# Gathers of values issued by SyncE instead of ScalarE, and two score slots for the last four units of the first mixer

## What was changed

- `load_values` moves from ScalarE's stream to SyncE's. Loads 5, 6, 8, 9 and 11 stand one unit earlier than before, loads 4, 7 and 10 three units later; load 3 stands at unit 76 and no longer at 70, load 2 at unit 64 as before.
- Load 0 is cut in two. Its first DMA (positions 0 to 2047) stands behind projection 47, when the value stores of the first four tiles have landed. Its second and load 1 stand behind projection 88, when all value stores have landed. Both stood behind ScalarE's eviction of projection 94.
- Units 60 to 63, the last four of mixer A, get lag 2 and alternate between both score slots. They stand behind the last projection in the list.
- Q 0 to 15 stand four units earlier: Q 0 behind unit 61 instead of 65, Q 15 behind unit 98 instead of 102. Q 16 to 47 stay.

Nothing is taken out of the computation, and the same bytes are moved.

```diff
-Q_AFTER = [NA + NUB * (k // 16) + 1 + 5 * (k % 16) // 2 for k in range(NQ)]
+Q_AFTER = [NA + NUB * (k // 16) + (1 if k >= 16 else -3) + 5 * (k % 16) // 2 for k in range(NQ)]
...
-        lag = 1 if u < NA else 2
+        lag = 1 if u < NA - 4 else 2
...
-            k = 0 if kind == "S" and i < NA else 6 - k
+            k = 0 if kind == "S" and i < NA - 4 else 6 - k
...
-            def load_values(k):
-
-                p, r = 4 + k // 3, (16, 1, 4)[k % 3]
-                if k >= 4:
-                    act.wait_ge(pv_mm, last_unit(k - 4) + 1)
-                elif k >= 2:
-                    act.wait_ge(proj_mm, NP)
...
-            loads = {last_unit(k - 4) + 4: k for k in range(4, 12)}
...
-                    if i == NP - 2:
-                        for k in range(4):
-                            act.wait_ge(vst_out[k], 16 * NTT)
-                        load_values(0)
-                        load_values(1)
...
-                    if i == NA:
-                        load_values(2)
-                    elif i == NA + 6:
-                        load_values(3)
-                    elif i in loads:
-                        load_values(loads[i])
...
+            def load_values(k, parts=range(8)):
+
+                p, r = 4 + k // 3, (16, 1, 4)[k % 3]
+                if k >= 4:
+                    sp.wait_ge(pv_mm, last_unit(k - 4) + 1)
+                elif k >= 2:
+                    sp.wait_ge(proj_mm, NP)
+                dst = vB[k % 4][:, 0:32 * 192].rearrange("p (b c) -> p b c", c=192)[:, :, 64:192]
+                if r == 1:
+                    sp.dma_start(out=dst, in_=v_r1[p - 4]).then_inc(vB_in[k % 4], 16)
+                else:
+                    src, per = (v_r16, 16) if r == 16 else (v_r4, 4)
+                    for n in parts:
+                        if n < 32 // per:
+                            sp.dma_start(out=dst[:, per * n:per * n + per, :], in_=src[p - 4, :, n, :, :]).then_inc(vB_in[k % 4], 16)
+
+            loads = {last_unit(k - 4) + (3, 7, 3)[k % 3]: k for k in range(4, 12)}
...
             for kind, i in SEQ:
+                if kind == "S" and i in loads:
+                    load_values(loads[i])
...
+                elif kind == "P" and i == NP // 2 - 1:
+                    for k in range(4):
+                        sp.wait_ge(vst_out[k], 16 * NTT // 2)
+                    load_values(0, [0])
+                elif kind == "P" and i == NP - 8:
+                    for k in range(4):
+                        sp.wait_ge(vst_out[k], 16 * NTT)
+                    load_values(0, [1])
+                    load_values(1)
                 elif kind == "P" and i in (NP - 6, NP - 1):
                     reload_x(NTT if i == NP - 6 else NTT + 1)
+                elif kind == "S" and i in (NA, NA + 12):
+                    load_values(2 if i == NA else 3)
```

## What the kernel has to compute

```python
proj = h @ w_in
qa, ka, va, qb, kb, vb = ...
oa = rms_norm(mixer_a(qa, ka, va, sinks_a), norm_a_g)
ob = rms_norm(mixer_b(qb, kb, vb), norm_b_g)
mix = jnp.concatenate([oa, ob], axis=-1) @ w_o
h = layer_norm(ALPHA * h + mix, ln1_g, ln1_b)
u = causal_dwconv(h @ w_up, conv_w, conv_b)
gate, val = u[..., :D_FF], u[..., D_FF:]
ff = (jax.nn.gelu(gate) * val) @ w_down
h = layer_norm(ALPHA * h + ff, ln2_g, ln2_b)
```

## The kernel as it stood

| | |
|---|---|
| median of three executions | 2011.47 us (2009.18 to 2016.6) |
| profiled execution | 2009.47 us |
| span of its slowest core (core 2) | 2007.6 us |
| spans of all cores | 1982.0 to 2007.6 us |
| TensorE matmuls busy, core 2 | 1661.4 us, 83% of the span |
| VectorE busy | 1284.9 us, 64% |
| ScalarE busy | 854.1 us, 43% |
| GpSimd busy | 604.0 us, 30% |
| SyncE's DMA queue | 186.78 MB, 27.4% of the DMA engines' time |
| ScalarE's DMA queue | 12.59 MB, 2.8% |

### Its profile

How to read it: one execution, slowest core, us unless ns; L and a number is a source line. 1 busy time by engine, 2 the same in 40 slices (tenths; PEclk the granted TensorE clock), 3 DMA queues, 4 the chain that set the end, 5 groups by cost and what they waited for, 6 DMA issues and landing times.

```text
span 2007.6 us, 30299 instructions; the slowest of 8 cores (1982.0 to 2007.6 us)
## 1 busy us (share of the span) xinstructions
PE 1661.4 (83%) x9414; PEld 803.8 (40%) x9568; DVE 1284.9 (64%) x2035; ACT 854.1 (43%) x1131; POOL 604.0 (30%) x673
## 2 busy tenths in 40 slices
PE   3788877869888763699899998898899999899995
PEld 1344433435444441244444444444434444434442
DVE  0344444646556661487697796796796795795882
ACT  1455555645556660444334333333333333333340
POOL 2000000000000101344544543543543543543634
PEclk9899996989889785799999999999999999999997
DMA  9375845764573319332332332332332331431321
GB/s 139 76 148 103 149 121 138 158 148 128 129 167 89 100 32 249 100 145 105 106 128 104 124 126 87 126 127 84 127 139 72 134 137 66 137 116 63 136 75 42
DMA packets 127581, 234.87 MB, mean 117 GB/s; under 512 B 55104, under 2 KB 99264, under 8 KB 111936
## 3 DMA queue, kind: packets, MB, share of 16 engines
q1 hardware_dynamic: 62368, 186.78, 27.4%
q0 software_dynamic: 27488, 33.56, 11.9%
q10 hardware_dynamic: 37568, 12.59, 2.8%
HBM read 228.70 MB, written 49.28 MB: 138 GB/s over the span
## 4 chain that ended last, share of the span: by engine, by line
PE 47%; DVE 21%; issue 17%; ACT 6%; DMA 3%; ACTq 3%; POOL 2%; DVEq 1%; another core or an unknown queue 0%; SPq 0%; POOLq 0%
PE pall L621 14%; PE pall L607 13%; PE pall L547 4%; ACT sb_pt L674 4%; PE pall L517 3%; PE pall L497 3%; PE pall L587 3%; DVE sb_ys L886 3%; DVE sb_ys L876 3%; PE pall L485 3%; DVE sb_ys L873 3%; ACTq L644 2%; DVE sb_ys L883 2%; DVE sb_xr L848 2%; PE pall L480 2%
## 5 line engine op out<-in xcount | busy, mean ns | idle before, releaser
L607 PE MATMUL pall<-sb_hT,sb_wu 128*128 128x512 bf16 x2746 | 641.8, 388 | 56.1 <-DVE sb_ys L886 50.1
L744 ACT ACTIVATE sb_ys<-pall,sb_cst 128x512 f32<-128x512 f32 x352 | 254.1, 772 | 494.7 <-PE pall L607 458.2
L607 PEld LDWEIGHTS pall<-sb_hT,sb_wu 128*128 128x128 bf16 x2816 | 277.3, 100 | 402.4 <-issue 95.4
L674 ACT ACTIVATE sb_pt<-pall 128x1024 bf16<-128x1024 f32 (+1 forms) x236 | 236.8, 1015 | 180.8 <-PE pall L517 152.2
L621 PE MATMUL pall<-sb_wd,sb_gT 128*128 128x512 bf16 x1383 | 303.9, 379 | 1.3
L974 POOL TENSOR_TENSOR sb_gT<-sb_ys 128x512 bf16<-128x512 f32 x176 | 192.0, 1091 | 227.8 <-ACT sb_ys L716 162.1
L797 DVE TENSOR_TENSOR sb_pt<-sb_pt,sb_tabB 128x1024 bf16<-128x1024 bf16 (+1 forms) x172 | 119.5, 700 | 153.9 <-ACT sb_pt L674 153.5
L997 POOL TENSOR_TENSOR sb_xr<-sb_xr,sb_gb 128x1024 f32<-128x1024 f32 x64 | 150.7, 2355 | 211.8 <-DVE sb_xr L863 211.8
L621 PEld LDWEIGHTS pall<-sb_wd,sb_gT 128*128 128x128 bf16 x1408 | 137.4, 98 | 164.5
L547 PE MATMUL pall<-sb_pt,sb_vB 128*128 128x128 bf16 (+1 forms) x1176 | 146.4, 288 | 55.8 <-DVE sb_osum L818 17.1
L716 ACT ACTIVATE sb_ys<-sb_ys 128x512 f32<-128x512 f32 x176 | 110.6, 628 | 189.3 <-DVE sb_ys L883 189.1
(11 more groups left out here) (79 smaller groups left out, 1544.7 us busy)
## 6 DMA issues: line engine op xcount, KB each, us to landing
sb_wu<-wup_d SPq DMA_DIRECT2D x88, 1024.0 KB, 4.8
sb_xb<-x_d SPq DMA_DIRECT2D x24, 1024.0 KB, 6.9
sb_xr<-x SPq DMA_DIRECT2D x32, 512.0 KB, 6.5
y<-sb_xr SPq DMA_DIRECT2D x32, 512.0 KB, 2.9
wup_d<-w_up POOLq DMA_DIRECT2D x11, 1024.0 KB, 16.4
sb_xb<-xT POOLq DMA_DIRECT2D x8, 1024.0 KB, 17.3
x_d<-sb_xb SPq DMA_DIRECT2D x8, 1024.0 KB, 11.4
accT_d<-sb_oT SPq DMA_DIRECT2D x64, 128.0 KB, 3.7
```

The lines of the kernel that those rows point to most:

```text
L607: mm = pe.matmul(pall[:, pair_banks(u)[half], :], lhsT=wu[k % NWU][:, kc, off + half * 128:off + half * 128 + 128], rhs=hT[t % 2][:, kc, : ...
L674: act.activation(out=pt[i % NPT][:, :, lo:512], in_=pall[:, SLOT_BANK[("S", i)]:SLOT_BANK[("S", i)] + 2, lo:512], func=AF.Exp, scale=0.125 ...
L744: act.activation(out=ys[n % NY][:, half, 0:TT], in_=pall[:, pair_banks(PAIRS_T * t + i)[half], :], func=AF.Identity, scale=col(C_CW + cc * ...
```

## Measured

The edit saved 1.6% of the run time.

The changed kernel takes 0.9842 of the time of the kernel before (95% interval 0.9815 to 0.987). Its profiled execution took 1980.35 us against 2009.47, 29.1 us less, where the sum had said 33.5; the forecast was 1976 us with a range of 1960 to 1997. The median over all its executions, 2016.2 us, is not used, since in two of the four behind it the cores of one die ran at a lower clock than the other die's; the others took 1980.21 and 1980.35 us, and a fifth execution 1983.57. On another chip the same kernel took 0.9821 (0.9788 to 0.9854), with 1976.7 us for its profiled execution.

What follows compares the result with a forecast made beforehand. ScalarE's own instruction stream, stalled issuing value gathers, was taken to hold up TensorE in attention. Core 6: 2007.1 - 24.1 - 11 = 1972.0, plus 2 for SyncE and 1.9 outside the span, gave 1976 us, range 1960 to 1997.

Steps and rivals of the forecast that it cites:

- Loads 0 and 1 leave ScalarE: Ahead of unit 58's exponential: the gathers issued between eviction and exponential go, gaining 5.4 us (bounds 4.7 and 5.4).
- Load 2 leaves ScalarE: Ahead of unit 65's exponential: its eight issues no longer stop ScalarE, gaining 4 us (bounds 2.3 and 4.6).
- Second slot and early Qs: Units 60 to 63: less TensorE idleness against Qs moved in, 0.5 us gain (-3.4 to 3.8); fewer Qs later, 1 (0 to 3.0).
- The sum of the beginning: Loads 0 to 2, second slot and moved Qs together: about 11 us gained on every core (bounds 3.6 to 16.8).
- The three changes of pair: Changes of head pair: TensorE's waits for the sum and ScalarE's copy go, 28.6 us on core 2, 24.1 on core 6.
- SyncE pays 2: Reload of x for Q 20 queued behind loads 5 and 6 on SyncE: 2 us lost (0 to 12).
- A: Rival: gathers on SyncE hold up reloads of x, so half of the gain goes; 1998 us; chance 0.13.
- C: Rival: gathers and x reloads share SyncE's in-order queue, seven reloads come late, kernel slower at 2064 us; chance 0.05.
- D: Rival: SyncE reaches the gathers too late, behind oT stores, and TensorE waits for vB; chance 0.02.
- Rival B: Issue time at the changes of pair was hidden anyway, only the beginning is won: 1998.5 to 2006 us; chance 0.08.
- The end: Channel mixer after attention: nothing in it is changed, so it moves forward as a block, 0 us.
- The slowest core: Core 6 was to become the slowest at 1972.0 us, plus 2 for SyncE, ahead of 1.9 outside the span.

Runs made afterwards that it cites:

- the loads alone: The gathers moved to SyncE as in the change, with score slots, lag and Q places as in the kernel before; 0.9833 of the time of the kernel before.

## Afterwards

### Why the prediction came out as it did

- **Loads 0 and 1 leave ScalarE: 5.4 us.** 5.5 measured. The cover on SyncE's side held: the projections were not slowed (233.3 us against 234.3), and Q 0 waits for ScalarE, not for x.
- **Load 2 leaves ScalarE: 4 us.** Mis-sized. In the old order it is worth 2.4, at the lower bound that TensorE's own idleness (2.34) had set; ScalarE's 4.61 us was taken because "the chain after it runs through ScalarE again", and that was the mistake. Most of ScalarE's idleness did not go but moved: with the load gone it waits 4.45 us for the scores behind Q 0. And TensorE waits for VectorE's `oT` and the banks of the groups 9.6 us with the load gone, 9.5 with it there.
- **Second slot and early Qs: +0.5, and +1 for Qs missing later.** Mis-sized as a pair, inside their joint bounds of -3.4 to 6.8, though the second falls below its own bound of 0: against the loads alone, units 58 to 69 lose 37.3 - 36.0 = 1.3 us and units 69 to 107 also 90.4 - 89.1 = 1.3. A loss stands where a gain of 1.5 was taken. The give-back later in pair 4 did not show at all; that stretch comes out near 88 or near 91 us on single cores, before the change too, and this goes with the granted clock: from 333 to 421 us before the change it is 0.96 on the three cores near 88 us and 0.91 on the four near 91. Core 2 was granted 0.96 there, and 0.89 from 329 to 420 us after the change. Why the clock falls on some cores and not on others stays open, and with it the second 1.3.
- **The sum of the beginning: 10.9.** This is the step that failed: 5.8 measured (bounds 3.6 to 16.8). The loads alone gave 141.7 - 133.4 = 8.3 where 5.4 + 4 had been taken, 1.1 less; the edits of order then took 135.9 - 133.4 = 2.5 back where 1.5 had been added, 4.0 less. Together that is the gap of 5.1 us.
- **The three changes of pair: 28.6 us on core 2.** The mechanism was right, as the loads put back on ScalarE show; the size was 25.3 on core 2. I set the waits that a change keeps (6.1 us now) against work that would shrink at a higher clock. The two waits fell by 22.5 and the stretches by 25.3; that the 2.8 between came from the clock, which did rise from 0.73 to 0.94, was not tested apart.
- **SyncE pays 2.** About right: waits for x of 0.8 to 2.4 us on three cores, and 1.1 us won by leaving out the later gathers. Rivals A and C needed 12 us at two changes or 4.8 at seven places and fall by the same rows; D needed a wait for `vB`, and there is none.
- **Rival B**, hidden issue time, falls with the loads put back on ScalarE. The Trainium skill's rule ("DMA: Bandwidth & Descriptors", section on SWDGE, HWDGE and iDMA, "Issuing engines are not separate DMA queues") says that starting DMAs from another engine saves only the sequencer's time, usually small beside the transfer. The first half agrees: from SyncE the longest issue is 12.8 us and the median landing 5.9, no better than from ScalarE (11.7 and 5.6). "Usually small" fits the median issue, 0.63 us beside those 5.9, but not the longest ones, and the sequencer's time was nearly the whole gain here: the loads alone bring it.
- **The end: 0.** Of core 2's 29.0 us, the part from the start of the last exponential on gave 3.9 (1267.8 to 1263.9) and the part ahead of unit 56 took 1.6; over all cores the part behind lay between 1254 and 1268 us before and between 1252 and 1264 after. Nothing in it is changed, and no run here tells why it moved.
- **The slowest core: core 6 at 1974.** Wrong. Core 6 ended at 1969.1, core 2 at 1978.6. The terms per core were those of one profiled execution, and the beginning was credited with 11 us on every core, where core 2 won 3.2. For core 2 the sum gives 1968.0 + 2 = 1970 us, 8.6 less than it took. That the total missed by only 4.4 us is in part luck: core 6's forecast, itself 4.9 us too high, lay above core 2's.

### What to carry to other kernels

Here the engine that issued the gathers also stood in the chain of exponentials and paid for each issue with its own time; they cost almost nothing on an engine that nobody waited for. (The eight later loads cost about 1 us in all.) The row to look at is an engine's idleness ended by "issue" behind its own sequencer's DMA. What such a stall is worth need not be what the stalled engine shows: ScalarE's 5.4 us at loads 0 and 1 came back whole, of its 4.61 at load 2 only 2.4, since other waits stood behind it there, and with another order of the work around it the same load was worth 8.9. Work that is put into a gap must fit what is waited for there: the moved Qs filled TensorE's idle time and yet delayed the next scores.

### What the runs showed of the hardware that was not expected

How long a gather takes to issue differed much more by the moment than by the engine that issued it: 0.52 to 12.8 us from SyncE (line 997, median 0.63), 0.53 to 11.7 from ScalarE before (median 0.65), 16.9 for one in an experiment. What sets the moment stays open. And an issue can be long for a DMA that only stands behind a gather. SyncE after the change, core 2: the first half of load 0 with the store of x behind it, then loads 5 and 6 with a reload of x behind them (a row takes instructions of one line together, with the gaps between them):

```profile
165.64 0.60 SPq L997 DMA_DIRECT2D sb_vB<-v_d  x1
166.34 14.21 SPq L1017 DMA_DIRECT2D x_d<-sb_xb  x1
...
417.05 11.05 SPq L997 DMA_DIRECT2D sb_vB<-v_d  x8
...
428.86 13.60 SPq L997 DMA_DIRECT2D sb_vB<-v_d  x2
442.55 1.70 SPq L1009 DMA_DIRECT2D sb_xb<-x_d  x1
```

The store of x took 14.21 us to issue; the gather ahead of it had taken 0.60. On the eight cores this store took 10.5 to 15.0 us, where it had taken 0.38 or 0.39 before, and it took 0.39 on all eight again in the run with loads 0 and 1 whole and late, which has no gather ahead of it. SyncE stood still for that time amid the projections, and none of them waited. The reload of x stands behind 25 us of gathers, from 417 to 442 us, and yet no Q on core 2 waited for x, and on the other cores 2.4 us at most: the lateness of 0 to 12 us that the prediction had bounded there came out near its lower end.
